# VectorE order of convolution taps and weight split for the x chunks of a pairwise state-space scan

### What does this kernel compute?

```python
xbc = silu(depthwise_causal_conv(h @ w_xbc, ssd_conv_w, ssd_conv_b))      # 4 taps
xs, bm, cm = split(xbc, [2048, 2048 + 4 * 128])                           # 4 groups
dt = softplus(dt_raw + ssd_dt_bias); a = -exp(ssd_A_log)
cb = einsum('bclgn,bcsgn->bgcls', Cc, Bc)
y_diag = einsum('bgrcls,bcsgrp->bclgrp', cb * Lmat, X)                    # X = xs * dt
states = einsum('bclgn,bgrcl,bclgrp->bcgrpn', Bc, decay_states, X)
y_off = einsum('bclgn,bcgrpn,bgrcl->bclgrp', Cc, prev_states, exp(a_cs))
y = (y_diag + y_off + ssd_D * xs) * silu(h @ w_z)
y = rmsnorm_per_group(y) * ssd_norm_g
```

### Which lines change?

In the step of each x chunk VectorE does the convolution taps of the chunk first and the low half of the next-but-one unit's weights second. In the steps of b and c, and of z and the gates, nothing is moved. No instruction is added or taken away.

```diff
             low("c", i)
             convolve("c", i)
             for j in range(GP):
+                convolve(f"x{j}", i)
                 low(f"x{j}", i)
-                convolve(f"x{j}", i)
                 cut(p + j)
                 if j > 0:
                     finish(p + j - 1)
```

### Where does the old version spend its time?

The page is one execution under the profiler, slowest core; times in us unless marked ns, Lnnn a source line. Parts: engine busy times, 40 slices in busy tenths (PEclk is TensorE's granted clock), DMA queues, the critical chain, the costliest instruction groups (busy, mean ns, idle before and its releaser), DMA issues. The chain is left out here.

```text
span 2790.1 us, 33129 instructions
## 1 busy us (share of the span) xinstructions
PE 2636.1 (94%) x12124; PEld 2124.5 (76%) x12124; DVE 1287.5 (46%) x1782; ACT 1119.0 (40%) x1711; POOL 186.5 (7%) x114
## 2 busy tenths in 40 slices
PE   7998999999999999998799989999999799799997
PEld 5886777788888888886577777777777587588885
DVE  7554453344443344433444436666545533533333
ACT  5444553242232323322456526666523443323221
POOL 1000000010001000001100000111113200100000
PEclk9999999999999999999899999999999899899998
DMA  3212121222223322232212123333222132122232
GB/s 117 68 61 80 61 68 68 83 98 98 97 90 97 100 98 95 94 96 78 69 66 69 68 85 102 114 102 114 76 98 99 60 106 71 50 98 98 96 97 78
DMA packets 69490, 241.46 MB, mean 87 GB/s; under 512 B 7968, under 2 KB 8992, under 8 KB 69264
## 3 DMA queue, kind: packets, MB, share of 16 engines
q1 hardware_dynamic: 69392, 240.14, 26.1%
HBM read 237.94 MB, written 2.16 MB: 86 GB/s over the span
## 5 line engine op out<-in xcount | busy, mean ns | idle before, releaser
L166 DVE TENSOR_TENSOR w_lo<-w_raw,w_hi 128x1024 fp32r<-128x1024 f32 (+1 forms) x422 | 519.3, 1231 | 830.5 <-ACT w_hi L155 830.0
L193 PE MATMUL acc<-h_hi,w_hi 128*128 128x512 f32 x2128 | 858.8, 404 | 21.6 <-PEq L230 11.9
L155 ACT ACTIVATE w_hi<-w_raw 128x1024 fp32r<-128x1024 f32 (+1 forms) x422 | 441.6, 1047 | 1019.5 <-PE acc L195 1016.3
L195 PE MATMUL acc<-h_hi,w_lo 128*128 128x512 f32 x2128 | 835.3, 393 | 0.0
L194 PE MATMUL acc<-h_lo,w_hi 128*128 128x512 f32 x2128 | 835.1, 392 | 0.0
L193 PEld LDWEIGHTS acc<-h_hi,w_hi 128*128 128x128 f32 x2128 | 403.1, 189 | 124.5 <-issue 41.8
L195 PEld LDWEIGHTS acc<-h_hi,w_lo 128*128 128x128 f32 x2128 | 402.8, 189 | 86.9
L194 PEld LDWEIGHTS acc<-h_lo,w_hi 128*128 128x128 f32 x2128 | 403.4, 190 | 84.4 <-issue 5.0
L193 PE MATMUL acc<-6_hid_hi,w_hi 128*128 128x512 f32 x352 | 136.9, 389 | 0.0
L194 PE MATMUL acc<-6_hid_lo,w_hi 128*128 128x512 f32 x352 | 136.9, 389 | 0.0
L195 PE MATMUL acc<-6_hid_hi,w_lo 128*128 128x512 f32 x352 | 136.9, 389 | 0.0
(11 more groups left out here) (435 smaller groups left out, 3524.7 us busy)
## 6 DMA issues: line engine op xcount, KB each, us to landing
w_raw<-in_w_gu SPq DMA_DIRECT2D x132, 512.0 KB, 3.2
w_raw<-in_w_down SPq DMA_DIRECT2D x48, 512.0 KB, 3.5
w_raw<-in_w_ssd SPq DMA_DIRECT2D x40, 512.0 KB, 3.7
w_raw<-in_w_swa SPq DMA_DIRECT2D x28, 512.0 KB, 3.2
w_raw<-in_w_gla SPq DMA_DIRECT2D x24, 512.0 KB, 3.2
w_raw<-in_w_da SPq DMA_DIRECT2D x24, 512.0 KB, 3.2
w_raw<-in_w_ssd_out SPq DMA_DIRECT2D x24, 512.0 KB, 3.2
w_raw<-in_w_xa SPq DMA_DIRECT2D x24, 512.0 KB, 3.2
```

The lines of the kernel that those rows point to most:

```text
L155: c.nc.scalar.activation(c.w_hi[:, k % 2, 0:chunks * P], c.raw[:, k % 2, 0:chunks * P], ACT.Copy).then_inc(c.hi_done, 1)
L166: c.nc.vector.tensor_tensor(c.w_lo[:, k % 2, 0:chunks * P], c.raw[:, k % 2, 0:chunks * P], c.w_hi[:, k % 2, 0:chunks * P].bitcast(F32), AL ...
L193: pe.matmul(out, hi, x_hi[:, j, 0:cols], start=first, stop=False)
L195: mm = pe.matmul(out, lo, x_hi[:, j, 0:cols], start=False, stop=final)
```

### How long did it take before?

| | us |
|---|---|
| median of 3 runs | 2793.22 |
| lowest and highest | 2792.83, 2796.24 |
| the profiled execution | 2792.17 |
| its span | 2790.1 |
| TensorE busy | 2636.1 (94%) |
| VectorE busy | 1287.5 (46%) |
| ScalarE busy | 1119.0 (40%) |
| three convolution taps, line 2831 | 72 instructions, 0.752 each |

### What happened to the run time?

Run time stayed within half a per cent, down by 0.32%.

| | before | after |
|---|---|---|
| median, us | 2794.45 (6 runs) | 2783.91 (6 runs) |
| lowest and highest, us | 2791.34 to 2796.24 | 2782.61 to 2793.03 |
| span of the profiled execution, us | 2790.1 | 2781.8 |
| TensorE busy, us | 2636.1 | 2629.8 |

The ratio of after to before is 0.9968, 95% interval 0.9954 to 0.9982. The changed kernel is faster by 0.32% (8.9 us), and the interval runs from 0.18% to 0.46%. One of the six runs of the changed kernel took 2793.03 us, the others 2782.6 to 2784.9.

What follows compares the result with a forecast made beforehand. The prediction took TensorE to bound the scan stage, other engines costing time only where it waits. Four groups at 0.65 us gave 2.6 us off 2793.2 us, so 2790.6 us, range 2787.4 to 2794.0.

Steps and rivals of the forecast that it cites:

- The place of the wait: Transposes behind chunk 0 of x1 wait for the SiLU of x0, 7.5 us in four waits; other x steps have room.
- Their earlier SiLU has no reader that waits: In the x steps other than x0, nothing waits for the SiLU that the change brings earlier; no gain counted there.
- The exchange of one wait for another: x0 step: the transposes' SiLU wait goes, low half about 1.4 us later makes a new wait; about 0.65 us gained per group.
- TensorE keeps it, since all behind it is tied to its own progress: Behind the transposes in the scan, the gain of 4 x 0.65 = 2.6 us, or 0.1%, stays in the kernel's time.

### Why the prediction missed

The prediction said 2.6 us faster, within a range that ended 5.8 us below the 2793.2 us of before. The kernel became 10.5 us faster by the medians and 8.9 us by the ratio (0.9968, interval 0.9954 to 0.9982), of which the traces place 6.9 us in the scan.

**The main cause.** TensorE waits less in each group, and behind the shorter wait its clock stays up. Before the change, TensorE idled 1.87 us once per group at the transposes behind chunk 0 of x1, and in three of the four groups its clock stood at the half rate behind this gap: seven matmuls of 0.63 us in a row in groups 1 and 2, 0.43 us apart instead of 0.23. With the change the gap is 1.40 us in groups 1 to 3, and the clock stays at full rate there. That is about 1.44 us in each of two groups, 2.9 us, on top of the 2.6 us of the shorter waits. It is shown from both sides. With the gap filled by six throwaway matmuls and VectorE's order untouched, the half rate went in all three groups, the kernel took 2789.4 us beside 2793.4 of before (0.9985, interval 0.9976 to 0.9994), and the mean granted clock rose from 0.9739 (30 executions) to 0.9759 (11). With a second wait of 1.57 us put into the changed kernel at this place, the kernel took 2797.3 us, the half rate came back in two of the three groups that had run at full rate, and the scan was 12.9 us longer than in the changed kernel: 7.4 us by the waits and 5.5 us behind them, nearly all of it in the groups with the half rate.

**The place of the wait: right in the main.** The prediction said that only the x0 step matters. With the change in the x0 steps alone the kernel took 2786.1 us beside 2793.4; with it in the x1 to x3 steps alone it took 2792.1 us beside 2793.4, with an interval on both sides of 1. Not quite nothing was left there, though: that kernel gained 0.65 us within the scan, 0.44 of it in group 0's x3 unit, where the kernel before has a wait for `13_x_to_end` that the row below shows (total us, times, longest us; 1665 to 2060 us) and that is gone with the change. "Their earlier SiLU has no reader that waits" missed this.

```profile
PE 13_pst L2665 <- DVE 13_x_to_end L2875: 0.2, 1, 0.2
```

**The exchange of one wait for another: right.** The prediction said that the SiLU wait of 1.87 us goes, that a new one of about 1.4 us for the low half takes its place one chunk earlier, and that the transposes come 0.65 us sooner. Measured in groups 1 to 3: a wait of 1.40 us, and the transposes 0.67 to 0.68 us sooner; in group 0, where chunk 0 had already waited 0.94 us, a wait of 2.38 us, and the transposes 0.60 us sooner; over four groups 2.63 us where 2.6 were forecast.

**The step that failed: "TensorE keeps it, since all behind it is tied to its own progress".** The sum ended at the start of the transposes and took the rest of x1 as equal in both kernels, which put the clock behind the wait at nothing, without a reason. It wasn't equal: from the transposes to the next state product it was 6.21 us before and 4.56 us after in group 1, 6.23 and 4.56 in group 2, and 4.77 and 4.55 in group 3, where the clock was full in both. So the missing terms were 1.44 + 1.46 = 2.9 us for the clock (the 1.44 and 1.46 being 6.21 and 6.23 less the 4.77 of the group without the half rate), about 0.2 us in each of groups 1 to 3 for what differs without the clock (0.6 to 0.7 us in all), and 0.7 us at other places, of which the change in x1 to x3 alone gives 0.6 us. With them the sum is 6.9 us, or about 2786.3 us from 2793.2, below the range. The row of the transposes was read for its wait; the rows right behind it, 0.63 us a matmul where the neighbours have 0.39, weren't read at all. That the sum of the waits alone came out at 2.6 us was no luck; that the range missed is the clock's term and the smaller ones beside it.

**The remaining 3.6 us** between the 6.9 in the scan and the 10.5 of the medians isn't a gain that any run pins on the change. The changed kernel's profiled execution was already 1.4 us ahead before the change could act. At one place of unchanged code, behind a wait of 2.37 us in one and 2.34 us in the other, the clock fell in the kernel before and not in the changed one, which gained 1.6 us there by luck. The kernel before ranged from 2789.3 to 2798.0 us over 30 runs. The interval of the ratio allows 5.0 us as well as 12.9.

**How far the 2.9 us of the clock can be trusted.** It is the difference of two profiled executions, and the number of groups in which the clock falls is in part chance. Over all executions the mean granted clock was 0.9739 before (30) and 0.9747 in the changed kernel (6); 0.0008 of 2790 us is about 2 us of full-rate time, an estimate, and so the same direction and a somewhat smaller size.

**What stays open.** Why the clock falls at one wait and not at another of the same length. At the wait of 1.87 us it fell in six of eight cases: in groups 0, 1 and 2 of the kernel before, and in groups 0, 2 and 3 of the kernel with the change in x1 to x3 alone; in both groups 0 a wait of about 1 us had come one chunk earlier. Behind a single wait of 1.40 us it never fell in six cases. Group 0 kept the half rate after the change, with a wait of 2.38 us there, and had it behind one of 2.90 us with the change in the x0 steps alone. The Trainium skill, "TensorE: Matmul & The Clock Gate", section "What's actually happening", says that the gate's observation of TensorE runs freely and doesn't start with the kernel, so that the point of a change varies. The traces agree in that the same wait in unchanged code ahead of the scan, 2.34 to 2.37 us, had the half rate behind it in five of the six profiled executions, those of the two kernels and of the four variants, and not in the changed kernel's, though two of the five waited 2.34 us like it; and the first slow matmul came 0.3 to 1.0 us behind the wait's end. That the phase decides it is not shown, as no run varied it.

### What carries over to other kernels?

Where TensorE is the busy engine, price a wait of 1 to 2 us with what follows it: read the duration of the next ten matmuls and the granted clock of the next 4 us, not the idle bracket alone. Here shortening four waits saved 2.6 us on their own account and, in the two profiled executions, 2.9 us more by the clock. Compare several executions where you can, since the clock doesn't fall at such a wait every time. When two consumers wait on one engine, the order that splits or shortens the longest gap can win even if almost the whole wait only changes its name, and filling a gap with work whose result is thrown away is a cheap test of what the clock costs.

### What did the runs show of the hardware?

- A gap of 1.87 us between matmuls was followed by a stretch at half rate (about 1769.8 to 1773.2 us in group 1) in six of eight cases, in two of which a gap of about 1 us had come one chunk earlier; single gaps of 1.40 us were followed by it in none of six, and gaps of 0.48 to 0.49 us in none of four.
- A gap of 2.34 to 2.37 us, in code that the two kernels and the four variants share, was followed by it in five of six executions. Where it was missing the kernel gained 1.6 us on the kernel before (granted clock 1.00 instead of 0.59 over 4 us).
- Two gaps of 1.40 and 1.57 us with one chunk of matmuls between them were followed by the half rate in two of three cases, in one for the whole 5 us of the window (mean granted clock 0.50), in the other for part of it (0.71).
- Six extra matmuls of 128x512 in each group, 1.55 us of work in a gap of 1.87 us, made the kernel 3.9 us faster by the medians (ratio 0.9985, interval 0.9976 to 0.9994).
